# A decoder block with three attention branches: side steps reordered, memory norms paired, MLP norm gains moved into the split weights

## The diff under test

Seven things are changed.

- The decay steps (`decay_e`, `decay_u`, `decay_f`, `decay_mm`, `decay_rows`) stand two to five pieces earlier, and no split stands among the queries before `("qa", 2)`. The hi and lo copies of the last block's FoX values become a step of their own (`late_values`) behind the decay logits, and the load of the Exp table a step behind `decay_mm`.
- The FoX output pieces (1, 0) and (1, 1) are used first among the `wo` pieces, with other PSUM banks for them.
- The norms of the two halves of the memory keys are computed together: one GpSimd step for both, and the second half has a region of `dup` of its own.
- Around the memory branch and the `wo` pieces, merges, turns, values and splits change places; merges come ahead of splits in several of them.
- The MLP's gains `g_mlp` are no longer applied to the turned activations (eight copies of 128x128 and eight subtractions of 128x128) but to the `up` weights when they are split: the ScalarE copy gets a scale and the VectorE subtraction becomes a multiply and subtract. The turned activations are copied whole, 128x512 at a time.
- The two squares of the MLP norm (128x512 each) become one of 128x1024, placed after `("up", 0, 2)`.
- The GpSimd sum of the two halves falls away with it.

```diff
-WO = [(1, 0), (0, 0), (0, 1), (1, 1), (2, 0), (2, 1)]
+WO = [(1, 0), (1, 1), (0, 0), (0, 1), (2, 0), (2, 1)]
...
-    ("qf", 0): [],
-    ("qf", 1): [("decay_e",)],
-    ("qf", 2): [("dup", 7), SPLIT],
-    ("qf", 3): [],
-    ("qa", 0): [("decay_u",), ("raw", J_QF), ("decay_f",), ("turn", "job", 7), ("ssq", J_QF), SPLIT],
-    ("qa", 1): [SPLIT, ("lay_keys", 0), ("lay_keys", 1), ("gate_bias",)],
-    ("qa", 2): [("decay_mm",), ("dup", J_QF)],
-    ("qa", 3): [("decay_rows",)],
-    ("qm", 0): [("turn", "job", J_QF), ("raw", J_QA), SPLIT],
-    ("qm", 1): [("decay_second",), SPLIT],
-    ("qm", 2): [],
-    ("qm", 3): [],
+    ("qf", 0): [("decay_e",), ("decay_u",)],
+    ("qf", 1): [("dup", 7), ("decay_f",)],
+    ("qf", 2): [("late_values",)],
+    ("qf", 3): [("raw", J_QF), ("turn", "job", 7), ("ssq", J_QF)],
+    ("qa", 0): [("decay_mm",), ("lay_keys", 0), ("lay_keys", 1), ("exp_table",)],
+    ("qa", 1): [("decay_rows",), ("gate_bias",)],
+    ("qa", 2): [("dup", J_QF), SPLIT],
+    ("qa", 3): [],
+    ("qm", 0): [("raw", J_QA), SPLIT, ("turn", "job", J_QF)],
+    ("qm", 1): [SPLIT],
+    ("qm", 2): [("decay_second",), SPLIT],
+    ("qm", 3): [SPLIT],
...
-    ("memk", 3): [SPLIT, ("raw", J_KM), ("raw", J_KM + 1), ("scores", 8), ("ssq", J_KM)],
-    ("memv", 0): [SPLIT, ("exp", 8), ("dup", J_KM)],
-    ("memv", 1): [("turn", "job", J_KM), ("ssq", J_KM + 1), SPLIT, ("turn", "probs", 8), ("scores", 9)],
-    ("memv", 2): [("values", 8), ("dup", J_KM + 1), SPLIT, ("exp", 9), ("out", 8), ("turn", "job", J_KM + 1)],
-    ("memv", 3): [SPLIT, ("memv",), ("scores", 10), ("turn", "probs", 9), ("room", "raw_late"), ("room", "q_hi"), ("room", "q_lo"), ("room", "mem_hi"), ("room", "mem_lo")],
-    ("wo", 1, 0, 0): [SPLIT, ("values", 9), ("out", 9)],
-    ("wo", 1, 0, 1): [("exp", 10), ("turn", "oT", 0), ("merge", 1, 0), SPLIT, ("turn", "probs", 10)],
-    ("wo", 0, 0, 1): [SPLIT, ("merge", 0, 0)],
-    ("wo", 0, 1, 0): [SPLIT, ("values", 10), ("out", 10), ("room", "swa_kv"), ("room", "dup"), ("room", "probs"), ("room", "pt0"), ("room", "pt1"), ("room", "vm")],
-    ("wo", 0, 1, 1): [SPLIT],
-    ("wo", 1, 1, 0): [SPLIT, ("turn", "oT", 2)],
-    ("wo", 1, 1, 1): [SPLIT, ("merge", 1, 1), ("merge", 0, 1)],
-    ("wo", 2, 0, 0): [("merge", 2, 0), SPLIT, ("room", "o_tok"), ("room", "oT_fox"), ("room", "gate0")],
-    ("wo", 2, 1, 0): [SPLIT, ("turn", "merged", 0), ("merge", 2, 1)],
+    ("memk", 3): [SPLIT, ("raw", J_KM), ("raw", J_KM + 1), ("scores", 8), ("ssq", J_KM), ("ssq", J_KM + 1)],
+    ("memv", 0): [SPLIT, ("exp", 8)],
+    ("memv", 1): [("dup", J_KM), ("dup", J_KM + 1), ("turn", "probs", 8), ("scores", 9), SPLIT],
+    ("memv", 2): [("exp", 9), ("values", 8), ("turn", "job", J_KM), ("turn", "job", J_KM + 1), ("out", 8), SPLIT],
+    ("memv", 3): [("turn", "probs", 9), ("memv",), ("scores", 10), SPLIT, ("room", "raw_late"), ("room", "q_hi"), ("room", "q_lo"), ("room", "mem_hi"), ("room", "mem_lo")],
+    ("wo", 1, 0, 0): [("values", 9), SPLIT, ("exp", 10)],
+    ("wo", 1, 0, 1): [("out", 9), SPLIT, ("turn", "probs", 10)],
+    ("wo", 1, 1, 0): [SPLIT, ("merge", 1, 0)],
+    ("wo", 1, 1, 1): [("turn", "oT", 0), ("values", 10), SPLIT],
+    ("wo", 0, 0, 0): [("out", 10), SPLIT, ("merge", 1, 1), ("room", "swa_kv"), ("room", "dup"), ("room", "probs"), ("room", "pt0"), ("room", "pt1"), ("room", "vm")],
+    ("wo", 0, 0, 1): [SPLIT, ("turn", "oT", 2), ("merge", 0, 0)],
+    ("wo", 0, 1, 0): [SPLIT],
+    ("wo", 0, 1, 1): [("merge", 0, 1)],
+    ("wo", 2, 0, 0): [("room", "o_tok"), ("room", "oT_fox"), ("room", "gate0")],
+    ("wo", 2, 0, 1): [("merge", 2, 0), SPLIT],
+    ("wo", 2, 1, 0): [("turn", "merged", 0), SPLIT],
+    ("wo", 2, 1, 1): [("merge", 2, 1), SPLIT],
     ("wout", 0, 0): [SPLIT, ("room", "oT0"), ("room", "oT1"), ("room", "gate2")],
     ("wout", 0, 1): [SPLIT, ("turn", "merged", 1)],
+    ("wout", 1, 0): [SPLIT],
+    ("wout", 1, 1): [SPLIT],
     ("wout", 0, 2): [SPLIT, ("room", "merged")],
-    ("wout", 0, 3): [SPLIT, ("residual", 0)],
+    ("wout", 0, 3): [("residual", 0), SPLIT],
     ("wout", 1, 2): [("turn", "hm", 0), SPLIT],
     ("wout", 1, 3): [("residual", 1), SPLIT],
-    ("up", 0, 0): [SPLIT, ("turn", "hm", 1)],
-    ("up", 0, 1): [SPLIT, ("mlp_stat",)],
+    ("up", 0, 1): [("turn", "hm", 1), SPLIT],
+    ("up", 0, 2): [SPLIT, SPLIT, ("mlp_square",)],
+    ("up", 0, 3): [SPLIT, SPLIT, ("mlp_stat",)],
...
+        def up_gain(n):
+            at = G_MLP + PIECES[n][2]
+            return vecs[:, at:at + 1]
...
+        def dup_of(job):
+
+            return dup[:, BANK:] if job > J_KM else dup
...
-            if kind == "hm":
-                return [(slice(k, k + 1), hmT[:, 0, 4 * i + k:4 * i + k + 1], hmT[:, 1, 4 * i + k:4 * i + k + 1], slice(0, P), G_MLP + 4 * i + k)
-                        for k in range(4)]
-            two = {"probs": pt, "u": uT[i % 2], "merged": mT}.get(kind)
+            two = {"probs": pt, "u": uT[i % 2], "merged": mT, "hm": hmT}.get(kind)
...
+                        if job == J_KM:
+                            continue
...
+                        if job > J_KM:
+                            both = slice(J_KM, J_KM + 2)
+                            rms(head_rstd[:, both, 0:heads], head_ssq[:, both, 0:heads], hd, head_stat, 2 * J_KM + 1)
...
-                        pool.wait_ge(mlp_squared, 2)
-
-                        gp.tensor_tensor(mlp_var[:], mlp_ssq[:, 0:1], mlp_ssq[:, 1:2], ALU.add).then_inc(mlp_stat, 1)
+                        pool.wait_ge(mlp_squared, 1)
+                        gp.tensor_scalar(mlp_var[:], mlp_ssq[:, 0:1], 1.0 / D, EPS, ALU.mult, ALU.add).then_inc(mlp_stat, 1)
                         pool.wait_ge(mlp_stat, 1)
-                        gp.tensor_scalar(mlp_var[:], mlp_var[:], 1.0 / D, EPS, ALU.mult, ALU.add).then_inc(mlp_stat, 1)
...
-                        copy(hi, landed).then_inc(w_hi_done, 1)
+                        if PIECES[n][0] == "up":
+                            copy(hi, landed, scale=up_gain(n)).then_inc(w_hi_done, 1)
+                        else:
+                            copy(hi, landed).then_inc(w_hi_done, 1)
...
-                        if j == NB - 1:
-                            wait_used(act, ("qf", 0))
-                        for i in range(2):
-                            copy(fox_v[:, j, 4 * i:4 * i + 4, 0:HD], banks[1 + i][:, P * (1 - i):P * (1 - i) + 256].rearrange("p (h d) -> p h d", d=HD),
-                                 scale=r).then_inc(v_hi, 1)
+                        if j < NB - 1:
+                            fox_values(j)
+                    elif what == "late_values":
+                        wait_used(act, ("qf", 0))
+                        fox_values(NB - 1)
+                    elif what == "exp_table":
+                        nc.scalar.activation(warm[:], minus_half[:, 0:1], ACT.Exp)
...
-                    elif what == "residual":
-                        half, = a
-                        act.wait_ge(resid, half + 1)
-                        cols = slice(half * BANK, (half + 1) * BANK)
-                        nc.scalar.activation(relu[:, cols], x_own[:, cols], ACT.Square, accum_out=mlp_ssq[:, half:half + 1]).then_inc(mlp_squared, 1)
+                    elif what == "mlp_square":
+                        act.wait_ge(resid, 2)
+                        nc.scalar.activation(relu, x_own[:], ACT.Square, accum_out=mlp_ssq[:, 0:1]).then_inc(mlp_squared, 1)
                     elif what == "act":
                         g, = a
+                        if g == 0:
+                            act.wait_ge(mlp_squared, 1)
...
-                        tt(lo, landed, hi.bitcast(F32), ALU.subtract).then_inc(w_lo_done, 1)
+                        lo_of(lo, landed, up_gain(n) if PIECES[n][0] == "up" else None, hi).then_inc(w_lo_done, 1)
...
-                        dve.wait_ge(head_stat, 2 * job + 2)
+                        dve.wait_ge(head_stat, 2 * min(job, J_KM) + 2)
```

More of the change, by code:

```diff
@@ L540, in out_bank @@
             return 4 + s % 2 if s < A_SWA else {8: 0, 9: 1, 10: 4}[s]
-        WO_BANK = dict(zip(WO, (0, 1, 5, 0, 1, 4)))
+        WO_BANK = dict(zip(WO, (0, 5, 1, 0, 5, 4)))
         oT = {0: oT_late[:, 0], 1: oT_fox, 2: oT_late[:, 1]}
@@ L576, in unit_source @@
                 src = dup
-                blocks = range(4 * half, 4 * half + 4)
+                blocks = range(4 * half, 4 * half + 4) if i <= J_KM else range(4, 8)
             elif kind == "oT":
@@ L756, in use @@
                             elif at == 1:
+                                pe.wait_ge(memv_lo, 2)
+                            elif at == 2:
                                 pe.wait_ge(outed, A_MEM)
-                            elif at == 2:
-                                pe.wait_ge(memv_lo, 2)
                             elif at == 3:
@@ L762, in use @@
                             elif at == 4:
-                                pe.wait_ge(multiplied, nth("merge", 0, 0))
```

(37 more changed lines are left out.)

3 lines of the change are left out of this document (1 added, 2 removed).

## What the kernel has to compute

```python
h = rmsnorm(x, g_mix)                       # x (1, 1024, 1024) f32
qa, ka, va, qf, kf, vf, fl, qm, gl = split(h @ w_in)
qa, ka, qf, kf, qm = per-head rmsnorm of each
ya = swa_attention(qa, ka, va, sinks, rel_bias) @ w_o_swa      # window 128, 8 heads of 64
log_f = log_sigmoid(fl + b_forget)
yf = forgetting_attention(qf, kf, vf, log_f) @ w_o_fox         # FoX: scores + cumsum(log_f) differences
mk, mv = split(rmsnorm(mem, g_mem) @ w_mem_kv)                 # 256 memory tokens, 4 heads of 128
ym = memory_attention(qm, rmsnorm(mk), mv) @ w_o_mem
gates = sigmoid(gl + b_gate)                # three gates of 1024 channels
x = x + (gates0 * ya + gates1 * yf + gates2 * ym) @ w_out
hm = rmsnorm(x, g_mlp)
x = x + square(relu(hm @ w_mlp_up)) @ w_mlp_down               # D_FF = 4096
```

## Baseline

| | |
|---|---|
| time, median of 3 runs | 392.45 us (392.16 to 393.59) |
| profiled execution | 391.78 us, span 389.7 us on the slowest core (386.8 to 389.7) |
| TensorE multiplying (PE) | 364.1 us, 93% of the span |
| TensorE weight load (PEld) | 308.2 us, 79% |
| VectorE (DVE) | 296.3 us, 76% |
| ScalarE (ACT) | 244.6 us, 63% |
| GpSimd (POOL) | 73.7 us, 19% |
| DMA | 90.77 MB, mean 233 GB/s |

### One profiled run, no edit

One profiled execution on the slowest core, in us unless ns is written; L12 is line 12 of the kernel. 1 busy time (PEld: TensorE's weight loads), 2 busy tenths in 40 slices (PEclk: granted clock), 3 DMA queues, 4 the chain that ended last, 5 costly groups with the idle time before them and its releaser, 6 DMA issues.

```text
span 389.7 us, 5330 instructions; the slowest of 8 cores (386.8 to 389.7 us)
## 1 busy us (share of the span) xinstructions
PE 364.1 (93%) x1928; PEld 308.2 (79%) x1928; DVE 296.3 (76%) x391; ACT 244.6 (63%) x367; POOL 73.7 (19%) x88
## 2 busy tenths in 40 slices
PE   6799999999997699999998998999789999999996
PEld 6799999999953367888877787778567888888884
DVE  1666564555554897889999878879978999998891
ACT  2556553644336347577678965685568888787870
POOL 2404342883420600004053122000000000000000
PEclk9699999999999899999999999989999999999999
DMA  7991344458998869698699994699999999999601
GB/s 115 293 318 44 107 149 108 161 156 254 245 304 243 230 180 262 187 300 225 198 249 298 311 280 130 141 308 286 295 329 347 295 362 292 317 346 314 278 3 54
DMA packets 32997, 90.77 MB, mean 233 GB/s; under 512 B 3587, under 2 KB 6828, under 8 KB 32716
## 3 DMA queue, kind: packets, MB, share of 16 engines
q1 hardware_dynamic: 30428, 85.20, 71.9%
q10 hardware_dynamic: 2544, 5.24, 5.2%
HBM read 87.80 MB, written 2.11 MB: 231 GB/s over the span
## 4 chain that ended last, share of the span: by engine, by line
PE 49%; DVE 23%; ACT 9%; DMA 7%; issue 4%; SPq 4%; POOL 3%; ACTq 0%; DVEq 0%
PE psum L625 15%; PE psum L627 14%; PE psum L626 14%; DVE w_lo L1351 7%; DMA xt_slot_landed<-in_x_feat 4%; ACT w_hi L1106 3%; PE psum L856 3%; DMA w_landed<-in_w_in 3%; DVE pt L1312 2%; POOL head_rstd L1030 2%; DVE stat L1462 2%; SPq L905 1%; SPq L900 1%; DVE dup L1398 1%; POOL head_rstd L1028 1%
## 5 line engine op out<-in xcount | busy, mean ns | idle before, releaser
L1351 DVE TENSOR_TENSOR w_lo<-w_landed,w_hi 128x1024 fp32r<-128x1024 f32 (+2 forms) x126 | 152.6, 1242 | 24.0 <-ACT w_hi L1106 22.9
L1106 ACT ACTIVATE w_hi<-w_landed 128x1024 fp32r<-128x1024 f32 (+2 forms) x127 | 129.8, 1052 | 32.0 <-PE psum L627 16.2
L625 PE MATMUL psum<-w_hi,xt_slot_hi 128*128 128x384 f32 x168 | 55.0, 327 | 0.4 <-DVE xt_slot_lo L1342 0.4
L627 PE MATMUL psum<-w_hi,xt_slot_lo 128*128 128x384 f32 x168 | 54.2, 323 | 0.0
L626 PE MATMUL psum<-w_lo,xt_slot_hi 128*128 128x384 f32 x168 | 54.2, 322 | 0.0
L1028 POOL TENSOR_SCALAR head_rstd<-head_ssq 128x8 f32<-128x8 f32 (+1 forms) x14 | 8.2, 586 | 136.4 <-DVE head_ssq L1385 136.3
L625 PE MATMUL psum<-w_hi,xt_own_hi 128*128 128x512 f32 (+3 forms) x80 | 30.8, 385 | 3.1 <-DVE w_lo L1351 2.4
L625 PEld LDWEIGHTS psum<-w_hi,xt_slot_hi 128*128 128x128 f32 x168 | 32.0, 190 | 1.0 <-DVE xt_slot_lo L1342 0.6
L626 PEld LDWEIGHTS psum<-w_lo,xt_slot_hi 128*128 128x128 f32 x168 | 32.0, 191 | 0.0
L627 PEld LDWEIGHTS psum<-w_hi,xt_slot_lo 128*128 128x128 f32 x168 | 32.0, 191 | 0.0
L627 PE MATMUL psum<-w_hi,xt_own_lo 128*128 128x512 f32 (+3 forms) x80 | 29.3, 367 | 0.0
(11 more groups left out here) (252 smaller groups left out, 757.7 us busy)
## 6 DMA issues: line engine op xcount, KB each, us to landing
w_landed<-in_w_in SPq DMA_DIRECT2D x38, 512.0 KB, 6.5
w_landed<-in_w_mlp_up SPq DMA_DIRECT2D x32, 512.0 KB, 19.7
w_landed<-in_w_mlp_down SPq DMA_DIRECT2D x32, 512.0 KB, 19.7
w_landed<-in_w_mem_kv SPq DMA_DIRECT2D x8, 512.0 KB, 11.3
w_landed<-in_w_out SPq DMA_DIRECT2D x8, 512.0 KB, 11.4
w_landed<-in_w_in SPq DMA_DIRECT2D x7, 516.0 KB, 11.8
row_slot<-in_x_rows SPq DMA_DIRECT2D x7, 512.0 KB, 7.0
xt_slot_landed<-in_x_feat SPq DMA_DIRECT2D x6, 512.0 KB, 5.3
```

The lines of the kernel that those rows point to most:

```text
L625: mm(out, a_hi, b_hi, start=first, stop=False)
L627: return mm(out, a_lo, b_hi, start=False, stop=last)
L1106: copy = lambda out, src, **scale: nc.scalar.activation(out, src, ACT.Copy, **scale)
L1351: tt(lo, landed, hi.bitcast(F32), ALU.subtract).then_inc(w_lo_done, 1)
```

## Timing with the edit

Faster: a run takes 3.8% less time than it did.

The changed kernel takes 378.02 us; the kernel before takes 392.45 us. The ratio is 0.962, with a 95% interval of 0.960 to 0.964. That is 14.4 us less, where 6.6 us were forecast: the direction was right and the size was not.

A forecast was written before the change was run, and what follows sets the result against it. The prediction took TensorE to bound the kernel, so only its idle time and clock could be won: 5.6 + 1 + 2 - 1 - 1 = 6.6 us off 392.45, so 385.9 us, between 381.5 and 390.5.

The forecast's parts named there:

- both waits named: Among the queries, 2.6 us for the decay logarithms and 3.0 us for `dup` were expected gone: 5.6 us.
- 1 us of clock: Among the queries the granted clock was 0.83, a loss of up to 1.7 us of ten; 1 us counted back.
- the failed step: Memory branch and output pieces: merges ahead of splits and paired memory norms were counted as 2 us gained.
- The MLP: wrong in sign: In the MLP, scaled subtractions add 2.0 us on VectorE against 1.4 us less for turned activations; 1 us charged.
- Waits coming back in the FoX heads: In the FoX heads, returning waits were charged as 1 us lost.

## Afterwards

### Why the prediction had the right direction and half the size

The changed kernel is 14.4 us faster (378.0 against 392.45 us), and 6.6 us were forecast. The main cause of the gain is that TensorE, the engine with the most work, lost most of its idle time among the queries, around the memory branch and the output pieces, and at the start of the MLP. On core 3, where its clock was at full speed there in both kernels, its waits between the first query piece and the first down piece fell from 16.5 to 4.6 us and the stretch from 204.7 to 191.3 us. The stretches of 3.4 us at half clock, which went too, are the smaller part: from the first query piece to the end the median core gained 14.6 us, and core 3, without any of them, 13.0 us. The median core's lead over the kernel before grew by 6.6 us in the queries, 2.0 in the memory branch, 4.9 in the output pieces of the branches and 1.4 up to the MLP. With the query part alone the kernel was 6 us faster than the kernel before (385.7 us), with the memory and output part alone 6.2 (385.45 us), with the MLP part alone 2.2 (389.6 us): the parts add up to the whole.

**The queries: both waits named were won, and the total matches in part by luck.** The prediction took away the waits of 2.6 and 3.0 us for the decay logarithms and the normed FoX queries, and counted 1 us of clock: 6.6 us. The lead grew by 6.6 us in that stage, in the whole change and with this part alone, and the kernel with this part alone was 6 us faster. But the terms are others. On core 3 the two waits were 2.0 and 3.0 us, and one of 0.8 stays, so they gave 4.2 us. The rest is a wait that the prediction does not have: at the first FoX head TensorE waited 2.2 us for `probs` on the cores at full clock, behind 12.4 us of VectorE's work on the decay rows and splits, and 0.5 us after the change, which gave 1.7 us. The clock gave next to nothing there on most cores. Seven of the eight cores had one or more stretches at half clock near the queries, but where one of 3.4 us came right ahead of the heads, the wait at the first head was 0.5 us instead of 2.2: from the first query piece to the first memory piece a core with such a stretch took 105.7 us and one without took 105.2 us, and after the change all took 99.1 us.

**The output pieces: the failed step.** The prediction said "VectorE is the limit there, and moving merges ahead of splits takes no work from it", and counted 2 us for the memory branch and the output pieces together. They gave 7.0 us, 2.0 and 4.9. It also read the size of the waits wrongly: of the 4.3 us for `w_lo`, 2.4 us lie at the start of the kernel, and only 2.0 at the end of the output pieces. There VectorE was indeed the limit, but the diff does take work from it: two rows lose their split, and two rows behind the first up pieces gain one each. VectorE's instructions in the stretch fall from 35 to 32 and its busy time from 25.2 to 23.0 us, and the stretch from 28.85 to 24.3 us. With both splits back and all splits ahead of the merges the whole change took 381.0 us, and TensorE waited 3.0 us for a merge that stood behind two splits. With the splits ahead but the two left in the MLP it took 378.3 us, with a wait of 0.8 us. The merges ahead of the splits, which the prediction argued about, are therefore worth little: nothing that the times can tell apart (ratios 0.964 and 0.962, with intervals that overlap), and 0.7 us in the traces. The prediction did not price the new order of the pieces at all: with the old order the kernel took 379.8 us, and TensorE waited 1.4 and 1.0 us for the window branch's output to be finished and turned, which the second FoX piece covers otherwise. The two effects overlap, since each wait is open only while the other does not hide it. The times give 2.7 us for the two splits and 1.8 us for the order; the traces of cores without a clock drop give 1.6 and 2.6 us. So both count, and which counts for more is not shown.

**The clock was counted in the wrong place.** The prediction gave 1 us of it back, among the queries, where it cost almost nothing. The kernel before also fell to half clock near 253 or 275 us on five of its eight cores, each time for 3.4 us, and there it cost 0.8 us on two cores (29.7 against 28.85 us for the output pieces) and 1.6 us on three (15.4 against 13.9 us for the stage behind them). The kernel after does not fall there, and with the waits put back one by one the half clock came back behind them: behind the wait of 3.0 us on seven cores of eight, behind the waits of 1.4 and 1.0 us on three.

**The MLP: wrong in sign.** The prediction charged 1 us because VectorE was busy 19.08 of 20 us there and 32 subtractions become multiply and subtract. The scaled form on 128x1024 took 1278 ns against 1247, so 1.0 us more in all instead of 2.0, and behind the first down piece the length did not change (72.9 against 73.05 us) although VectorE had 1.2 us more to do. What the prediction set against it only as VectorE's work, the turned activations, was also a wait of TensorE's: 1.1 and 0.3 us around the first up pieces, and 0.4 us for the residual, which the change puts ahead of a split. That part alone gained 2.2 us. In the whole change this room also pays for the two splits that moved here; with the memory and output part alone the first up pieces take 1.1 us longer, with the whole change they don't.

**Waits coming back in the FoX heads: not seen.** The prediction charged 1 us. The largest wait there, 2.2 us for `probs` on the cores at full clock, became 0.5 us instead. With the query part alone the lead at the start of the FoX heads was 5.9 us and at the end of the kernel 7.3 us.

### What to carry to other kernels

When a change reorders a list of steps, count for each stretch how much work every engine has in it before and after. A step that only seems to change its place may have left the stretch, and the engine named as the limit is the one for which that pays. Price each wait of the busiest engine that the new order can cover, not only the longest ones, and add the half clock that stands behind it in the profile's rows only where TensorE does not wait for another engine's chain right after: among the queries here it would have waited anyway. Look up where in time a wait lies before it is counted in a stage; a row over the whole span does not say. The scaled subtractions added work to a nearly full VectorE and cost nothing, as it kept ahead of TensorE; look at the waits, not at the busy share.

### What the runs showed of the hardware

- TensorE's granted clock fell to 0.50 for 3.4 us behind idle times of 3.1 us, but not on every core. In the kernel before a core with waits of 2.0 and 3.0 us among the queries kept 1.00, while seven others fell; with all splits back in the output pieces, one core of eight kept 1.00 behind the wait of 3.0 us.
- It also fell behind shorter ones. With the old order of the output pieces, the waits of 1.4 and 1.0 us within 4 us of each other were followed by it on three cores and not on the other five of the same execution, and those three lost 1.5 us. In the kernel before it fell at 253 us on two cores, where the last wait was one of 0.7 us, 2.5 us earlier, that all eight cores had.
- A half clock can cost nothing. Where TensorE next waited for a chain of VectorE's, the wait was 0.5 us with a half clock of 3.4 us ahead of it and 2.2 us without.
- A multiply-and-subtract of VectorE with a scale of one value per partition took 1278 ns on 128x1024 from and to SBUF, against 1247 ns for the plain subtraction: 31 ns more. From PSUM on 128x512 the difference was 63 ns. ScalarE's copy of 128x1024 rose by 90 ns with such a scale (1147 against 1057 ns).
- VectorE was busy 20.00 of 20 us in the MLP beside a TensorE busy 20.00. The stage from the first down piece to the end took 73.0 to 73.4 us on all cores, before and after, so this did not hold TensorE up.
